# A gated-delta trunk layer: k left unscaled, its lengths folded into each head's decay rows, and the outputs' squares moved to ScalarE

**Profiler page.** The page is one execution under the profiler, slowest core; times in us unless marked ns, Lnnn a source line. Parts: engine busy times, 40 slices in busy tenths (PEclk is TensorE's granted clock), DMA queues, the critical chain, the costliest instruction groups (busy, mean ns, idle before and its releaser), DMA issues.

```text
span 2530.2 us, 39569 instructions
## 1 busy us (share of the span) xinstructions
PE 2384.1 (94%) x14398; PEld 1738.1 (69%) x14398; DVE 1001.6 (40%) x2052; ACT 934.5 (37%) x2443; POOL 289.0 (11%) x196
## 2 busy tenths in 40 slices
PE   6989999999999999999999999839999999999994
PEld 3455656566666656565655554329999999999993
DVE  2547574746556575744424523750001000100012
ACT  3154555546364645544421113312232232223212
POOL 0012221202111221201100000000100110101000
PEclk7989999999999999999999999959999999999997
DMA  9511212120201212021333312267887888688864
GB/s 330 212 52 37 67 26 77 26 77 1 74 29 36 67 36 67 1 76 36 136 150 108 114 69 100 83 218 246 292 297 244 278 288 301 232 282 296 280 227 159
DMA packets 196567, 362.53 MB, mean 143 GB/s; under 512 B 8922, under 2 KB 70311, under 8 KB 193355
## 3 DMA queue, kind: packets, MB, share of 16 engines
q1 hardware_dynamic: 190027, 341.77, 38.6%
q0 software_dynamic: 6400, 18.88, 3.0%
HBM read 319.97 MB, written 40.65 MB: 143 GB/s over the span
## 4 chain that ended last, share of the span: by engine, by line
PE 91%; DVE 3%; DMA 2%; ACT 1%; issue 1%; SPq 0%; POOL 0%; DVEq 0%; ACTq 0%; POOLq 0%
PE bank L610 32%; PE bank L2058 20%; PE bank L2072 10%; PE bank L1493 5%; PE bank L1738 5%; PE bank L796 3%; PE bank L1511 2%; PE bank L788 2%; PE bank L865 1%; PE bank L854 1%; PE bank L781 1%; PE bank L870 1%; DMA arena<-in_ada_w 1%; PE bank L845 1%; PE bank L869 1%
## 5 line engine op out<-in xcount | busy, mean ns | idle before, releaser
L610 PE MATMUL bank<-arena 128*128 128x512 f32 (+1 forms) x2496 | 929.9, 498 | 14.8 <-DMA arena<-in_w_in 12.8
L2058 PE MATMUL bank<-arena 128*128 128x144 f32 x4096 | 512.7, 286 | 5.1 <-ACT arena L2091 5.1
L2058 PEld LDWEIGHTS bank<-arena 128*128 128x128 f32 x4096 | 509.4, 190 | 5.3 <-ACT arena L2091 5.3
L610 PEld LDWEIGHTS bank<-arena 128*128 128x128 f32 x2496 | 375.8, 192 | 170.6 <-issue 167.1
L2140 DVE TENSOR_TENSOR arena<-arena,bank 128x144 f32<-128x144 f32 x128 | 38.9, 304 | 706.5 <-ACT arena L2099 706.5
L2072 PE MATMUL bank<-arena 128*128 128x144 f32 x2048 | 257.2, 286 | 0.7 <-DVE arena L2140 0.7
L2072 PEld LDWEIGHTS bank<-arena 128*128 128x128 f32 x2048 | 253.8, 189 | 1.9 <-DVE arena L2140 0.9
L796 PEld LDWEIGHTS bank<-arena 128*128 128x128 f16 x1296 | 98.5, 98 | 170.0 <-issue 156.8
L970 ACT ACTIVATE arena<-bank 128x384 f16<-128x384 f16 (+1 forms) x360 | 160.2, 496 | 141.2 <-PE bank L796 102.8
L2099 ACT ACTIVATE arena<-bank 128x144 f32<-128x144 f32 x128 | 37.3, 291 | 464.1 <-PE bank L2058 464.1
L641 ACT ACTIVATE arena<-bank 128x512 f32<-128x512 f32 (+1 forms) x156 | 76.6, 492 | 252.3 <-PE bank L610 251.9
(11 more groups left out here) (274 smaller groups left out, 2671.8 us busy)
## 6 DMA issues: line engine op xcount, KB each, us to landing
arena<-in_exp_w_gate SPq DMA_DIRECT2D x32, 2048.0 KB, 10.0
arena<-in_exp_w_up SPq DMA_DIRECT2D x32, 2048.0 KB, 15.5
arena<-in_exp_w_down SPq DMA_DIRECT2D x32, 2048.0 KB, 10.6
arena<-in_w_in SPq DMA_DIRECT2D x52, 512.0 KB, 5.0
arena<-in_ada_w SPq DMA_DIRECT2D x24, 1024.0 KB, 7.7
side_dram<-arena SPq DMA_DIRECT2D x20, 576.0 KB, 3.3
arena<-side_dram SPq DMA_DIRECT2D x20, 576.0 KB, 3.9
arena<-g_dram SPq DMA_DIRECT2D x16, 576.0 KB, 4.7
```

The costliest lines, as they stand in the source:

```text
L610: ins = nc.tensor.matmul(unit_bank(order, name)[:, 0:n], w[:, k, :], hT3[:, k, at:at + n], start=(k == 0), stop=(k == KD - 1))
L2058: last = nc.tensor.matmul(banks[3 + f % 2][:, m * CAP:(m + 1) * CAP], w_unit[2 * half + m][:, k, col:col + P], xsT[:, k, :], start=(k == 0 ...
```

**Timings so far.**

| what | value |
|---|---|
| median of 3 runs | 2529.03 us (2526.37 to 2529.47) |
| the profiled execution | 2532.0 us, its span 2530.2 us |
| TensorE busy (matmul) | 2384.1 us, 94% |
| VectorE busy | 1001.6 us, 40% |
| ScalarE busy | 934.5 us, 37% |
| GpSimd busy | 289.0 us, 11% |
| mean granted clock of TensorE | 0.971 |
| chain that ended last | PE 91%, DVE 3%, DMA 2%, ACT 1%, issue 1% |

**Reference program.**

```python
# one layer, 8 heads of 128 channels, 1152 tokens (128 context, 1024 latent), per head and direction
qkv = silu(short_conv(proj[..., OFF_Q:OFF_G], conv_w))
q = l2norm(q) * 128 ** -0.5
k = l2norm(k)
g = jnp.cumsum(g, axis=-1)                        # log decays
decay = jnp.exp(jnp.where(incl, g[..., :, None] - g[..., None, :], -jnp.inf))
lmat = jnp.where(strict, (k * beta) @ k.T * decay, 0.0)
sol = triangular_solve(lmat + I, [v * beta, k * beta * exp(g)])
attn = (q @ k.T) * decay
v_new = u - w @ S                                 # scan over the chunks
o = (q * exp(g)) @ S + attn @ v_new
S = S * exp(g_last) + (k * exp(g_last - g)).T @ v_new
# both directions are summed
o = o_f + flip(o_b)
o = o * lax.rsqrt(jnp.mean(o * o, axis=-1, keepdims=True) + EPS) * onorm_g * jax.nn.silu(gate)
# around it: modulated norm and projection before; merge, output projection, 16 routed experts after
```

**Patch.** k is no longer scaled. It is turned first, its squares are summed token by token by ScalarE out of the turned tiles, and the logarithm of its length is added to the columns of decays; these columns are turned into 6 x 128 rows on TensorE, copied by VectorE, written to DRAM and spread over the partitions, now within each head. The reciprocals of the lengths go into the per-token factors of the scan and of the outputs. The product with the matrix of ones, the scaling of k and the prologue's decay rows are gone. At a head's end the sum of both directions moves from GpSimd to VectorE, the squares and their sums to ScalarE (which evicts the unit of `end1` after them), and the product and reduction on GpSimd and VectorE go. `q2` moves ahead of `A0` in `ORDER`, and `FILLS` puts 29 products (all short) behind q's turn and in front of v's, 11 behind the products of k, and so none at `end2`, where 8 were.

```diff
+        k_log, k_rec, q_arg = take(NT), take(NT), take(NT)
+        g_cols = take(2 * NT)
+        gcb_k, ndec_k, kd_k = [take(NT) for _ in range(2)], [take(NT) for _ in range(2)], [take(NT) for _ in range(2)]
+        g_rows = take(3 * P)
...
-        USES = {0: ["qT", "kT", "kk"], 1: ["nk", "vT", "kq"]}
+        USES = {0: ["kT", "qT", "kk"], 1: ["gT", "vT", "kq"]}
 
...
-        BY_DVE = {(d, n) for d in range(2) for n in ["vT", "kk", "res", "oT", "fix"] + [f"P{b}" for b in LEVELS]}
+        BY_DVE = {(d, n) for d in range(2) for n in ["gT", "vT", "kk", "res", "oT", "fix"] + [f"P{b}" for b in LEVELS]}
...
-        ORDER = ("q1", "q0", "v0", "k0", "g0", "A0", "B0", "q2", "v1", "v2", "k1", "k2", "g1", "g2", "A1", "A2", "B1", "B2")
+        ORDER = ("q1", "q0", "v0", "k0", "g0", "q2", "A0", "B0", "v1", "v2", "k1", "k2", "g1", "g2", "A1", "A2", "B1", "B2")
...
-        FILLS = {"start": 6, "nk": 5, "qT": 16, "kk": 16, "Y20": 8, "Y21": 8, "Y22": 2, "X0": 1, "X1": 1, "X2": 1, "res": 2, "fix": 4, "end1": 6}
+        FILLS = {"start": 6, "kT": 5, "qT": 29, "kk": 11, "Y20": 8, "Y21": 8, "Y22": 2, "X0": 1, "X1": 1, "X2": 1, "res": 2, "fix": 4, "end1": 6}
...
+        def load_decays(sp, h):
+
+            all_drained(sp, h, 1, "gT")
+            sp.dma_start(g_dram[bass.ds(h, 1), :].rearrange("o (g r c) -> (o r) g c", g=3, r=6), g_rows[0:6, :].rearrange("p (g c) -> p g c", g=3)).then_inc(sem("g_saved"), 16)
+            sp.wait_ge(sem("g_saved"), 16 * h + 16)
             for d in range(2):
-                if what != "state":
-                    sp.dma_start(grow[d], g_dram[bass.ds(h + d * H, 1), :].to_broadcast([P, T])).then_inc(sem(f"head_in{d}"), 16)
-                if what != "decay":
-                    sp.dma_start(S[d][1], (a["state_dn_fwd"], a["state_dn_bwd"])[d].rearrange("b l h k v -> (b l h k) v")[bass.ds(h * P, P), :]).then_inc(sem(f"head_in{d}"), 16)
...
-        k_square = dm_flat[1]
...
+            def turn_tokens(d, name, src):
+                for g in range(3):
+                    if name != "kT":
+                        drained(pe, h, d, name, g)
+                    for i in range(3):
+                        last = nc.tensor.transpose(TRI[d][g][:, i * P:(i + 1) * P], src[:, tcol(3 * g + i):tcol(3 * g + i) + P], ident)
+                    last.then_inc(sem(f"filled{d}"), 1)
+
             fill("start")
             pe.wait_ge(sem("scan_done"), h + 1)
-            pe.wait_ge(sem("sq_ready"), h + 1)
-            for b, (at, n) in enumerate(SPAN):
-                nc.tensor.matmul(TRI[1][b][:, 0:n], ones, k_square[:, at:at + n], start=True, stop=True).then_inc(sem("filled1"), 1)
-            fill("nk")
+            pe.wait_ge(sem("qk_silu"), 2 * h + 1)
+            turn_tokens(0, "kT", kT)
+            fill("kT")
             pe.wait_ge(sem("qk_silu"), 2 * h + 2)
+            turn_tokens(0, "qT", qT)
+            pe.wait_ge(sem("columns"), 5 * h + 2)
             for g in range(3):
-                for i in range(3):
-                    last = nc.tensor.transpose(TRI[0][g][:, i * P:(i + 1) * P], qT[:, tcol(3 * g + i):tcol(3 * g + i) + P], ident)
-                last.then_inc(sem("filled0"), 1)
+                nc.tensor.transpose(TRI[1][g][0:6, 0:P], g_cols[:, 6 * g:6 * g + 6], ident).then_inc(sem("filled1"), 1)
             fill("qT")
-
-            for d, name in ((0, "kT"), (1, "vT")):
-                pe.wait_ge(sem("k_normed" if d == 0 else "v_ready"), h + 1)
-                for g in range(3):
-                    drained(pe, h, d, name, g)
-                    for i in range(3):
-                        last = nc.tensor.transpose(TRI[d][g][:, i * P:(i + 1) * P], (kT, vT)[d][:, tcol(3 * g + i):tcol(3 * g + i) + P], ident)
-                    last.then_inc(sem(f"filled{d}"), 1)
+            pe.wait_ge(sem("v_ready"), h + 1)
+            turn_tokens(1, "vT", vT)
 
...
-                if j == 1:
-                    act.wait_ge(sem("qk_silu"), 2 * h + 1)
-                    nc.scalar.activation(k_square[:, 0:CTX], kT[:, 0:CTX], ACT.Square)
-                    nc.scalar.activation(k_square[:, CTX:T], kT[:, LAT0:LAT0 + LAT], ACT.Square).then_inc(sem("sq_ready"), 1)
...
-            for b, (at, n) in enumerate(SPAN):
-                filled(act, h, 1, "nk", b)
-                nc.scalar.activation(k_square[:, at:at + n], TRI[1][b][:, 0:n], ACT.Ln, bias=eps_c).then_inc(sem("drained1_act"), 1)
-            all_drained(act, h, 1, "nk")
-            nc.scalar.activation(k_square, k_square, ACT.Exp, scale=-0.5).then_inc(sem("rnorm"), 1)
-            evac("nk")
-
-            for g in range(3):
-                filled(act, h, 0, "qT", g)
-                for i in range(3):
-                    t = 3 * g + i
-                    last = nc.scalar.activation(kq_flat[0][:, t * P:(t + 1) * P], TRI[0][g][:, i * P:(i + 1) * P], ACT.Square, accum_out=q_norm[:, t:t + 1])
-                last.then_inc(sem("drained0_act"), 1)
-            all_drained(act, h, 0, "qT")
-            nc.scalar.activation(q_norm, q_norm, ACT.Ln, bias=eps_c).then_inc(sem("q_ln"), 1)
-            act.wait_ge(sem("q_ln"), h + 1)
-            nc.scalar.activation(q_norm, q_norm, ACT.Exp, scale=-0.5, bias=qscale_c)
+
+
+            def squares(name, junk, sums, kept=None):
+                for g in range(3):
+                    filled(act, h, 0, name, g)
+                    for i in range(3):
+                        t = 3 * g + i
+                        last = nc.scalar.activation(junk[:, t * P:(t + 1) * P], TRI[0][g][:, i * P:(i + 1) * P], ACT.Square, accum_out=sums[:, t:t + 1])
+                    if kept is not None:
+                        last = nc.scalar.activation(flat(kept, g), TRI[0][g][:, 0:384], ACT.Copy)
+                    last.then_inc(sem("drained0_act"), 1)
+                all_drained(act, h, 0, name)
+
+            squares("kT", dm_flat[1], k_rec, ktok)
+            nc.scalar.activation(k_log, k_rec, ACT.Ln, bias=eps_c).then_inc(sem("lengths"), 1)
+            act.wait_ge(sem("lengths"), 3 * h + 1)
+            nc.scalar.activation(k_rec, k_log, ACT.Exp, scale=-0.5).then_inc(sem("lengths"), 1)
+            evac("kT")
+            squares("qT", kq_flat[0], q_norm)
+            nc.scalar.activation(q_norm, q_norm, ACT.Ln, bias=eps_c).then_inc(sem("lengths"), 1)
             evac("qT")
-
-            for g in range(3):
-                filled(act, h, 0, "kT", g)
-                nc.scalar.activation(flat(ktok, g), TRI[0][g][:, 0:384], ACT.Copy).then_inc(sem("drained0_act"), 1)
 
             for d in range(2):
                 act.wait_ge(sem("gdiff"), 2 * h + d + 1)
                 nc.scalar.activation(dm_flat[d], dm_flat[d], ACT.Exp).then_inc(sem("decay_exp"), 1)
+            act.wait_ge(sem("columns"), 5 * h + 5)
+            nc.scalar.activation(q_norm, q_arg, ACT.Exp, scale=-0.5, bias=qscale_c)
...
-            evac("end1")
+            act.wait_ge(sem("o_added"), h + 1)
+            for t in range(NT):
+                last = nc.scalar.activation(kq[1][:, t, :], kq[0][:, t, :], ACT.Square, accum_out=orow[:, t:t + 1])
+            last.then_inc(sem("o_sumsq"), 1)
             act.wait_ge(sem("o_sumsq"), h + 1)
             nc.scalar.activation(orow, orow, ACT.Ln, scale=1.0 / P, bias=eps_c).then_inc(sem("o_ln"), 1)
             act.wait_ge(sem("o_ln"), h + 1)
             nc.scalar.activation(orow, orow, ACT.Exp, scale=-0.5).then_inc(sem("o_rstd"), 1)
+            evac("end1")
...
             def decay_arguments(d):
+
                 dve.wait_ge(sem(f"head_in{d}"), 32 * h + 32)
-                if d == 1:
-                    dve.wait_ge(sem("k_normed"), h + 1)
                 for t in range(NT):
                     last = nc.vector.tensor_scalar(dm_flat[d][:, t * P:(t + 1) * P], grow[d][:, t * P:(t + 1) * P],
-                                                   tab["gcb"][:, t, bass.ds(h + d * H, 1)], 0.0, ALU.subtract, ALU.min)
+                                                   gcb_k[d][:, t:t + 1], 16.0, ALU.subtract, ALU.min)
                 last.then_inc(sem("gdiff"), 1)
 
-            decay_arguments(0)
-            dve.wait_ge(sem("rnorm"), h + 1)
-            nc.vector.tensor_tensor(kT[:, 0:CTX], kT[:, 0:CTX], k_square[:, 0:CTX], ALU.mult)
-            nc.vector.tensor_tensor(kT[:, LAT0:LAT0 + LAT], kT[:, LAT0:LAT0 + LAT], k_square[:, CTX:T], ALU.mult).then_inc(sem("k_normed"), 1)
-            decay_arguments(1)
+            def of_head(name, d):
+                return tab[name][:, :, bass.ds(h + d * H, 1)].rearrange("p t o -> p (t o)")
+
+
+            dve.wait_ge(sem("lengths"), 3 * h + 1)
+            for d in range(2):
+                nc.vector.scalar_tensor_tensor(g_cols[:, d * NT:(d + 1) * NT], k_log, -0.5, of_head("gc", d), ALU.mult, ALU.add).then_inc(sem("columns"), 1)
+            for d in range(2):
+                nc.vector.scalar_tensor_tensor(gcb_k[d], k_log, 0.5, of_head("gcb", d), ALU.mult, ALU.add).then_inc(sem("columns"), 1)
+            dve.wait_ge(sem("lengths"), 3 * h + 2)
```

(66 more changed lines are left out.)

**After the run.** Slower: a run takes 1.1% more time than it did.

| | before | changed |
|---|---|---|
| median | 2529.03 us (2526.37 to 2531.48, 5 runs) | 2555.82 us (2549.53 to 2568.70, 5 runs) |
| ratio | | 1.0106, 95% interval 1.0078 to 1.0135 |
| profiled execution, its span | 2532.0, 2530.2 us | 2568.7, 2566.3 us |
| TensorE busy | 2384.1 us | 2383.7 us |
| ScalarE busy | 934.5 us | 945.8 us |

The kernel became slower, by 26.8 us. TensorE's busy time hardly fell, though products of about 14 us are gone: the profiled execution has spells at half the clock, in which the same products take longer. With TensorE's loop written out, and so without the stops, it is 2375.5 us.

What follows compares the result with a forecast made beforehand. TensorE was taken to bound the heads: 5 us of new waits less 1.75 us of removed work, about 3 us at each of seven turns, 21 us, damped a little to 2547 us, range 2525 to 2560.

Steps and rivals of the forecast that it cites:

- The removed product counts in full, 1.75 us a head: On TensorE in each head: dropping the product with the matrix of ones, less three small turns, saves 1.75 us.
- 0.7 us at the output turn: At a head's end: 7 products cover until 975.9, normed outputs come at about 976.6, so TensorE waits 0.7 us.
- 2.6 us at q's turn: At a head's turn: each bank of q's turn waits for k's squares and copies on late ScalarE, 2.6 us.
- 0.4 us for the columns, 0.3 us for the bank of k0: Further TensorE costs per turn: decay columns 0.4 us; k0's bank, waiting for q0's eviction behind q's squares, 0.3 us.
- About 1 us at the triangles' first turn: Decay rows pass VectorE, DRAM, VectorE, ScalarE, GpSimd behind v's copies; the triangles' first turn waits about 1 us.
- Seven turns of 3 us, 21 us, damped: Over seven turns between heads: about 3 us net each, 21 us, damped a little for overlapping waits to 2547 us.
- The way to a faster kernel: ScalarE reaches k's squares early, waits under 1 us remain, removed work shows: 2519 us; faster by over 0.2% 0.15.

**Why the prediction was right, and where its sizes were off.**

The change takes a product off TensorE, which was busy without a gap through the heads, and moves k's lengths into a longer chain over ScalarE, VectorE and DRAM. The forecast was 2547 us (2525 to 2560), slower; measured were 2555.82 us against 2529.03 us.

**The main cause.** At each turn from one head to the next TensorE now waits for ScalarE and VectorE. The stretch from a head's last outputs to the triangles' first turn went from 38.13 to 41.22 us, with waits of 4.18 us in it, where the removed product had taken 2.10 us. 3.5 us of the waits stand on the new way of k's lengths: 1.77 us at q's turn and at the turn of the decay columns, behind ScalarE's squares of k, and 1.75 us at the triangles, behind VectorE's work on the decays. The other 0.66 us stand at the output turn (the turning of a head's normed outputs at its end). With TensorE's loop written out, so that nothing else disturbs, a period, from one output turn to the next, is 143.6 us against 140.5 us before, and the kernel takes 2551.7 us against 2530.0 us: 21.7 us. Two cuts in the waiting chain alone, the copy of k's tokens moved from ScalarE to VectorE and the reset of the triangles moved into VectorE's idle time, brought the period to 141.4 us and the kernel to 2535.9 us, against 2529.1 us for the kernel before beside it. That pins most of the loss on this chain. The places of the side units are not its cause: with them put back, and 15 products ahead of the output turn again, the kernel took 2576.6 us. Nor is the new end of a head by itself: put alone into the kernel before, it took 2529.1 us against 2530.0 us.

**"The removed product counts in full, 1.75 us a head": not measured by itself, but it fits.** 4.18 us of waits less 1.75 us would be 2.4 us, 3.09 us were found. The difference may be time that the matmul rows hold as busy, since a row's modelled end runs past the start of the next (the output turn shows 1.20 us, the next row starts 1.04 us after it), once for each interrupted stretch.

**"0.7 us at the output turn": right.** 0.66 us, in each of the seven turns from head to head.

**"2.6 us at q's turn": nearly, 2.2 us.** The row ahead of it ends at 876.36 us and the columns are turned at 879.77 us, after a wait of 0.24 us of their own; the 3.17 us between hold a turn that takes 0.98 us where nothing holds it up (k's, 872.83 to 873.81 us). Of these 2.2 us the rows show 0.32, 0.61 and 0.60 us as idle. The mechanism was as put: ScalarE began k's squares 15.55 us behind the start of the stretch (875.36 - 859.81), where 15.8 us had been reckoned, and each bank passed to q only behind its squares and its copy.

**"0.4 us for the columns, 0.3 us for the bank of k0": 0.24 us and none.**

**"About 1 us at the triangles' first turn": 1.75 us.** The prediction put the decays behind v's copies, rightly, but gave no sum for this 1 us and named neither of the two pieces that the trace shows. One is the reset of the triangles (1.4 us), which stood between v's copies and the decays' arguments: with the reset moved ahead of the wait for k's lengths, TensorE's waits at this place fell from 10.5 to 2.6 us in all. The other is a single slow instruction. Of the 18 small operations that make the decays' arguments, 17 keep the pace of the kernel before (0.20 us from one start to the next), and the last takes 1.30 us instead of 0.28 us. It starts just behind GpSimd's masking of the other direction's decays, which in the kernel before did not fall together with the arguments:

```profile
893.15 1.30 DVE L1055 TENSOR_SCALAR arena<-arena 128x128 f32<-128x128 f32 x1
893.12 1.26 POOL L1240 TENSOR_SCALAR_AFFINE_SELECT arena<-arena 128x1152 f32<-128x1152 f32 x1 [85.83 <-ACT arena L944]
```

This 1.0 us lies on the chain to the triangles in every head. That taking it out would shorten a head by as much was not tried.

**"Seven turns of 3 us, 21 us, damped": six of 3.1 us and one of 1.2 us.** The sum of the parts was sound, 4.2 us of waits found for 5 forecast and 3.09 us net for about 3. The damping to 18 us for waits that overlap was not borne out: with the loop written out all the waits of a turn stand one behind the other, and 21.7 us are lost. The seven periods there sum to 1027.1 us against 1006.1 us before, 21.0 us more, of which one spell at half clock is 1.6 us.

**The missed step: the jump of TensorE's loop.** The forecast took the cut from 15 to 7 products ahead of the output turn to cost only the 0.7 us. The missing products also uncover the jump back of TensorE's loop over the heads, which the prediction doesn't name. Two heads in a row look like this on TensorE of the changed kernel, first with a stop:

```profile
1010.27 1.20 PE L886 MATMUL bank<-arena 128*128 128x128 f32 x9 [0.66 <-DVE arena L1199]
1015.87 7.95 PE L602 MATMUL bank<-arena 128*128 128x512 f32 x12 [4.40 <-issue]
...
1159.07 1.20 PE L886 MATMUL bank<-arena 128*128 128x128 f32 x9 [0.66 <-DVE arena L1199]
1160.11 5.32 PE L602 MATMUL bank<-arena 128*128 128x512 f32 x12
```

The stop of 4.40 us has no releaser that the trace knows, and the 12 instructions behind it take 7.95 us instead of 5.32 us. With the loop written out no such stop is left in the trace, and with 15 products ahead of the output turn again one of 0.5 us is. The medians of 2555.8 and 2551.7 us put the jump at about 4 us of the kernel; they weren't timed side by side, and the range of the second (2550.4 to 2555.5 us) lies within that of the first (2549.5 to 2568.7 us), so this size is rough. What stays open is why some jumps stop TensorE and others don't, and whether that makes the spread of the first.

The chance of 0.74 for slower was borne out. The way to a faster kernel rested on ScalarE reaching k's squares early enough, and it reached them 15.55 us into the stretch, when TensorE had been through k's turn since 14.0 us (873.81 - 859.81).

**What to carry to other kernels.**

When one engine is busy without a gap, work taken off it pays only if what replaces it is ready in time: add up the replacing chain across all engines from the last thing that it depends on, in each engine's program order, and set it against the work left to cover it. Here 1.75 us a head were saved, by the rows of the kernel before, and so 4.84 us of delay brought in (3.09 + 1.75). An engine's idle time just ahead of such a chain is where everything belongs that does not need the chain's data: a reset of 1.4 us standing behind a wait instead of ahead of it cost 1.2 us in a period of 143.6 us. And the products queued at a loop's end can cover not only the wait for data but the jump back as well: with 15 of them the longest stop was 0.5 us, with 7 the stops were 4.1 to 5.2 us.

**What the runs showed of the hardware.**

**A loop that jumps back can fetch instructions, and the fetch can stop TensorE.** The trace has a DMA queue for instructions, q8, with packets of 16 KB. In the changed kernel it is silent in three of the first six periods; the queues (packets, MB, share of 16 engines) from 281.5 to 426.4 us:

```profile
q1 hardware_dynamic: 7560, 6.37, 14.8%
q14 instruction: 5, 0.04, 0.1%
```

and from 426.4 to 575.6 us, a period that begins with a stop of 4.97 us:

```profile
q1 hardware_dynamic: 7560, 6.37, 14.4%
q8 instruction: 9, 0.15, 0.5%
```

All three stops stand at the start of a period with nine such packets, and no period without them has a stop. In the kernel before each of the first six periods has eight or nine packets and none has a stop; 15 products were queued there ahead of the output turn and the jump. Within the stop at 1011.5 us lies one of them, which took 3.7% of 16 engines' 4.5 us, 2.7 us for one packet, while the side unit's store and load kept the engines busy:

```profile
q1 hardware_dynamic: 1096, 1.07, 78.9%
q8 instruction: 1, 0.02, 3.7%
```

The trace doesn't name the engine that these packets serve; that writing out TensorE's loop alone changed their number, from 63 to 74, and ended the stops, speaks for TensorE. The Trainium skill, "Runtime: NRT & Kernel Launch", section on instruction fetch mechanics, says that a taken branch whose target isn't at hand forces a DMA fetch of the target before execution goes on; the trace agrees, with stops of 4.1 to 5.0 us. It also puts what is at hand at a window of two pages. Here, if the packets are TensorE's, the measurement differs: a period that fetches takes nine packets, and yet the periods between, with some 780 matmuls in 143.6 us, jumped back and ran without any packet on that queue.

**Waits can cost the clock as well, short ones too.** Behind the stop of 4.40 us the granted clock was at the lower of its two levels (1.2 GHz), and then full again. Stretches of the changed kernel (from:to us, length, busy time and count by engine, granted clock, DMA share, GB/s):

```profile
1015.87:1021.10 5.23, 5.23 (x7) 2.20 (x8) 0.00 (x0) 3.09 (x4) 0.00 (x0) 0.51 0.31 116
1021.10:1023.50 2.40, 2.40 (x7) 1.08 (x6) 0.00 (x0) 0.00 (x0) 0.00 (x0) 1.00 0.00 0
```

With the loop written out, and so with no stop, the waits of q's turn did the same once, in the period of 145.2 us. Stretches of that kernel:

```profile
1007.00:1010.40 3.40, 1.96 (x12) 1.24 (x13) 0.66 (x5) 3.34 (x19) 0.00 (x0) 0.98 0.02 5
1010.46:1013.90 3.44, 3.44 (x18) 3.44 (x18) 1.20 (x8) 2.61 (x19) 0.00 (x0) 0.53 0.01 3
```

In the first, TensorE ran q's and the columns' turns in pieces with waits of 0.41, 0.55, 0.61 and 0.24 us; in the second its clock was at the lower level, and the 58 short instructions there took 8.19 us instead of 6.64 us. In the same place of other heads the same waits cost no clock. So a wait of half a microsecond can cost more than itself, and not each time. Longer waits cost the clock each time they stood there: with the side units in their old places TensorE waited between 2.5 and 3.9 us for a side unit's bank and between 2.1 and 2.9 us at the triangles in each of the seven heads of the loop, and the granted clock fell in each. A stretch of that kernel, in its second head:

```profile
312.60:319.50 6.90, 4.24 (x24) 3.95 (x23) 6.90 (x15) 3.23 (x6) 1.66 (x1) 0.51 0.00 1
```

**GpSimd's masking held up one VectorE instruction, in every head.** The operation is the subtraction of a column from 128x128 numbers in float32, followed by the smaller of the result and a constant. This is its duration (lowest, median and highest, in ns) in the kernel before and in the changed one:

```profile
L1058 DVE TENSOR_SCALAR arena<-arena x144: 275/283/292, 131.0 to 1136.6; 128x128 f32<-128x128 f32 x144
L1055 DVE TENSOR_SCALAR arena<-arena x144: 280/284/1315, 161.1 to 1189.3; 128x128 f32<-128x128 f32 x144
```

The median is the same, and eight of the 144, one in each head, take 1.30 us. Each of the eight starts 0.02 or 0.03 us behind the start of GpSimd's masking (L1240, 1.26 us) and ends within 0.1 us of its end. It is not the place in the row of 18 that matters: with the side units in their old places the slow one was the thirteenth in one head and the fifteenth in another, where GpSimd started earlier in the row (at 895.40 us, the slow one at 895.55 us). In the kernel before the masking never ran beside these operations, and none was slow. Other VectorE work was not held up: the two resets of the triangles took 1.41 us beside the masking in the kernel before and 1.40 us without it in the changed one. Which property of the operation matters was not tried.
